# The third activation sum at the entry of the block products on GpSimd, the gate product ahead of the root, the final tiles stored in halves

## Chip, core and metric

One core of a Trainium2 chip. The metric is the device time of one execution of the whole program in microseconds, as the median of several runs. TensorE is PE in the profile, its weight load PEld, VectorE is DVE, ScalarE ACT, GpSimd POOL, SyncE SP.

## What is computed

Two layers of a diffusion backbone over 128 context tokens and 512 latent tokens, width 1024, all in float32. Cut to what matters here:

```python
def _conv_ffn(h, w_up, conv_w, conv_b, w_down):
    u = h @ w_up                                   # 1024 -> 2 * 2816
    up = jnp.pad(u, ((0, 0), (pad, pad), (0, 0)))
    u = sum(up[:, i:i + T] * conv_w[i] for i in range(CONV_W)) + conv_b
    a, gate = jnp.split(u, 2, axis=-1)
    return (jax.nn.silu(gate) * a) @ w_down

def _layer(x, cond, mixer, ...):
    sh1, sc1, ga1, sh2, sc2, ga2 = _modulation(cond, ada_w, ada_b)
    h = _rmsnorm(x, g_pre_mix) * (1.0 + sc1) + sh1
    mixed, side = mixer(_split_proj(h, w_in))
    x = x + ga1 * _rmsnorm(mixed @ w_out, g_post_mix)
    h = _rmsnorm(x, g_pre_ffn) * (1.0 + sc2) + sh2
    x = x + ga2 * _rmsnorm(_conv_ffn(h, w_up, conv_w, conv_b, w_down), g_post_ffn)
    return x, side
```

`mixer` is retention plus attention over the 640 tokens; the change does not touch it. The outputs are x after both layers, and cached keys, values and states.

## The kernel before

The program is written by hand, one stream of instructions per engine, with semaphores between them; nothing is scheduled by a tool, so the order in the code of each engine is the order on the chip. Work of a layer: input projection, retention and attention, output projection, a turn (residual, norm, modulation), up projection with convolution, down projection, and a turn into the next layer. The residual x lies in SBUF as five tiles of 128 tokens by 1024.

**Three products for one.** Each matrix is held as a rounded high part and a low part (`w_hi`, `w_lo`, `aT_hi`, `aT_lo`), and each product is three matmuls: high by low, low by high, high by high. ACT makes a high part by a copy, DVE the low part as the difference. The low part therefore always follows the high part and reads two tensors of SBUF.

**The up projection.** Weights stream from HBM in slots of 128x1024 (`raw`). The first two column pairs (of 22) are made plainly: `up_opening` (lines 2461 to 2476; its last pass, L2475, reads `aT_lo` of the last tile) and `up_product` (lines 2448 to 2459). The other 20 pairs use seven products of half-size blocks in the place of eight (`block_product`, matmuls on lines 2597 to 2599), which needs sums of blocks of the activations and of the weights. The activation sums are made once in each layer, at the entry, in `s_sum` (three buffers of 128x1288):

- first sum, `h_part(1,0) + h_part(1,1)`: DVE, L1680, at the end of `turn_ffn`
- second, the first less `h_part(0,0)`: DVE, L1990
- third, `h_part(0,0) - h_part(1,0)`: DVE, L1991
- fourth, `h_part(0,1)` less the second: GpSimd, L684

`s_high` on ACT (L1238) splits each sum and `s_low` on DVE (L1938) takes its low part. GpSimd makes the weight sums of each pair (`first_sum` L649, `second_sum` L653, `third_sum` L660, `fourth_sum` L664) and the product with the gate (`gated`, L669). In DVE's stream the entry goes on with the convolution of the plain columns (`column_conv`, L1925 to L1931, from PSUM), low parts of weight blocks (`block_low`, L1942), and the sums that put the block products together: `first_with_sixth` L1953, `with_seventh` L1958, `gate_late` L1963 (waits for the fourth product of a pair), `gate_sum` L1967. The sixth product of a pair waits for its `block_low` and for `first_with_sixth`. Pairs are done in turn in a loop on each engine, two to an iteration; `nth(i, e)` counts them.

**The end of a tile.** `post_tile` (lines 1625 to 1642) adds the normed projection to x, tile by tile, in both turns of a layer, 20 times in all. Left and right half of the columns differ: the left half's product with the gates is made in `first_half` (L1730) before, the right half comes from PSUM. ACT has squared and summed the tile (`tile_squares`, L908, which counts `y_sq`) and then takes the root (L913, `post_std`). DVE then does

```python
                dve.wait_ge(post_std, at(post_std, layer, i + 1))
                dve.reciprocal(rstd[:, tt:tt + 1], std[:, tt:tt + 1]).then_inc(post_rstd, 1)
                # left half, L1637: x = y * rstd + x
                # right half, L1639: zt = psum * rstd * gate
                dve.tensor_tensor(x[:, tt, W:D], x[:, tt, W:D], zt[:], ALU.add).then_inc(x_done, 1)
```

After the last layer SP stores each tile as one DMA of 128x1024 (L589) when `x_done` counts it, and the program ends when all have landed.

## Time and profile before

| | |
|---|---|
| median of 3 runs | 1603.74 us (1601.09 to 1604.45) |
| span of the profiled execution (first to last instruction) | 1601.0 us |
| PE busy | 1575.8 us, 98% |
| PE weight load busy | 1389.2 us, 87% |
| DVE busy | 1275.6 us, 80% |
| ACT busy | 794.1 us, 50% |
| GpSimd busy | 379.2 us, 24% |
| granted TensorE clock, mean | 0.998 |
| HBM | 121 GB/s over the span |

The profile is of one execution, with a span of 1601.0 us; the profiler gives no other time for it, so this span is the execution's own time here, next to the 1601.09 us of the fastest run. A share of busy time is a mean over stages. Consecutive instructions of DVE and ACT overlap by some 0.08 us in the records: the next starts before the last one's end. A duration includes the time in which an instruction has been issued but is held up at a port. Idle time before an instruction stands in brackets with what ended it. Layer 0 and layer 1 run the same code about 780 us apart.

### The profile page before, as it was taken

The page shows a single profiled execution, that of the slowest core. Times are in us where ns is not written, and L with a number is a line of the kernel's source. Part 1 is how long each engine was busy: PE and PEld are TensorE (multiplying, and loading weights), DVE is VectorE, ACT ScalarE, POOL GpSimd, SP SyncE. Part 2 cuts the span into 40 slices and gives each one's busy share as a digit, 9 for nine tenths or more (in the row PEclk, how much of TensorE's full clock was granted, in tenths as well). Part 3 has the DMA queues.
Part 4 walks back from the last instruction along what each step waited for, and adds up shares of the span by engine and source line. Part 5 has one row for each costly group of instructions (what it writes and reads, how often), then busy time and mean ns, then how long its engine had stood idle before and what let it go on. Part 6 is the DMA issues. An engine that isn't in the chain of part 4 may idle for free.

```text
span 1601.0 us, 28310 instructions
## 1 busy us (share of the span) xinstructions
PE 1575.8 (98%) x9688; PEld 1389.2 (87%) x9688; DVE 1275.6 (80%) x2255; ACT 794.1 (50%) x1483; POOL 379.2 (24%) x302
## 2 busy tenths in 40 slices
PE   8999999999999999999999999999999999999998
PEld 6788898689999999888878889967899999998886
DVE  7876677968999999966669556987689999998575
ACT  5433235638655565533383323274766565563333
POOL 0031033001455455200000400700035455541000
PEclk9999999999999999999999999999999999999999
DMA  9343265361222222454414414736312222335451
GB/s 369 122 132 111 74 222 179 95 168 55 66 81 89 79 92 79 148 168 158 152 40 145 138 54 134 260 107 146 79 64 82 80 91 79 92 92 178 125 184 66
DMA packets 65494, 195.04 MB, mean 122 GB/s; under 512 B 15361, under 2 KB 16769, under 8 KB 65153
## 3 DMA queue, kind: packets, MB, share of 16 engines
q1 hardware_dynamic: 50114, 175.54, 35.1%
q10 hardware_dynamic: 15296, 18.39, 3.5%
q8 instruction: 53, 0.87, 0.3%
q14 instruction: 31, 0.25, 0.1%
HBM read 187.05 MB, written 6.85 MB: 121 GB/s over the span
## 4 chain that ended last, share of the span: by engine, by line
PE 84%; DVE 7%; issue 2%; ACT 2%; DMA 1%; ACTq 1%; DVEq 0%; SPq 0%
PE bank L2087 14%; PE bank L2088 13%; PE bank L2089 13%; PE bank L2597 10%; PE bank L2599 10%; PE bank L2598 10%; DMA raw<-in_stream 1%; PE bank L2393 1%; PE bank L2457 1%; PE bank L2455 1%; PE bank L2453 1%; PE bank L2380 1%; PE bank L2109 1%; DVE w_lo L1354 1%; PE bank L2277 1%
## 5 line engine op out<-in xcount | busy, mean ns | idle before, releaser
L778 ACT ACTIVATE w_hi<-raw 128x1024 fp32r<-128x1024 f32 (+1 forms) x120 | 123.1, 1029 | 389.0 <-PE bank L2089 325.1
L1354 DVE TENSOR_TENSOR w_lo<-raw,w_hi 128x1024 fp32r<-128x1024 f32 (+1 forms) x128 | 156.3, 1228 | 162.4 <-ACT w_hi L778 162.2
L2087 PE MATMUL bank<-w_hi,aT_lo 128*128 128x512 f32 x520 | 210.5, 405 | 2.1 <-DVE aT_lo L1787 2.0
L2088 PE MATMUL bank<-w_lo,aT_hi 128*128 128x512 f32 x520 | 206.0, 396 | 0.0
L2089 PE MATMUL bank<-w_hi,aT_hi 128*128 128x512 f32 x520 | 205.6, 395 | 0.0
L2597 PE MATMUL bank<-aT_hi,w_lo 128*128 128x322 f32 x640 | 199.8, 312 | 4.5 <-DVE u L1953 4.5
L2598 PE MATMUL bank<-aT_lo,w_hi 128*128 128x322 f32 x640 | 199.4, 312 | 0.0
L2599 PE MATMUL bank<-aT_hi,w_hi 128*128 128x322 f32 x640 | 198.6, 310 | 0.0
L1252 ACT ACTIVATE w_hi<-raw 128x512 fp32r<-128x512 f32 x200 | 117.8, 627 | 105.8 <-POOL raw L660 105.8
L2087 PE MATMUL bank<-w_hi,m_lo 128*128 128x512 f32 x400 | 158.5, 396 | 0.0
L2088 PE MATMUL bank<-w_lo,m_hi 128*128 128x512 f32 x400 | 157.3, 393 | 0.0
L2089 PE MATMUL bank<-w_hi,m_hi 128*128 128x512 f32 x400 | 157.2, 393 | 0.0
L1942 DVE TENSOR_TENSOR w_lo<-raw,w_hi 128x512 fp32r<-128x512 f32 x200 | 140.7, 734 | 0.0
L2597 PEld LDWEIGHTS bank<-aT_hi,w_lo 128*128 128x128 f32 x640 | 120.7, 189 | 6.0 <-DVE u L1953 5.0
L2598 PEld LDWEIGHTS bank<-aT_lo,w_hi 128*128 128x128 f32 x640 | 121.3, 190 | 0.0
L2599 PEld LDWEIGHTS bank<-aT_hi,w_hi 128*128 128x128 f32 x640 | 121.3, 190 | 0.0
L2087 PEld LDWEIGHTS bank<-w_hi,aT_lo 128*128 128x128 f32 x520 | 98.2, 189 | 26.5 <-DVE aT_lo L1787 3.4
L2089 PEld LDWEIGHTS bank<-w_hi,aT_hi 128*128 128x128 f32 x520 | 98.4, 189 | 23.3
L2088 PEld LDWEIGHTS bank<-w_lo,aT_hi 128*128 128x128 f32 x520 | 98.4, 189 | 20.8
L649 POOL TENSOR_TENSOR raw<-raw 128x512 f32<-128x512 f32 x40 | 52.6, 1316 | 258.6 <-DVE bank L1983 137.4
L639 POOL TENSOR_TENSOR bias<-bias,masks 128x192 f32<-128x192 f32 (+1 forms) x48 | 59.1, 1269 | 198.0 <-DMA bias<-in_bias 198.0
L2599 PE MATMUL bank<-s_hi,w_hi 128*128 128x322 f32 x320 | 99.8, 312 | 0.0
(287 smaller groups left out, 3865.9 us busy)
## 6 DMA issues: line engine op xcount, KB each, us to landing
raw<-in_stream SPq DMA_DIRECT2D x304, 512.0 KB, 3.6
lead<-in_lead SPq DMA_DIRECT2D x16, 512.0 KB, 10.6
bias<-in_bias ACTq DMA_DIRECT2D x8, 896.0 KB, 10.3
na_v<-vn ACTq DMA_DIRECT2D x2, 1280.0 KB, 5.6
x<-in_xs SPq DMA_DIRECT2D x4, 512.0 KB, 12.4
vt<-na_v ACTq DMA_DIRECT2D x16, 128.0 KB
gb_mix<-gates ACTq DMA_DIRECT2D x2, 1024.0 KB, 6.2
gb_ffn<-gates ACTq DMA_DIRECT2D x8, 256.0 KB, 4.5
```

Of the source, the lines that this page charges most:

```text
L639: i_ = pool.tensor_tensor(part, part, masks[:, m0 * CG:(m0 + n) * CG].rearrange("p (g c) -> p g c", c=CG).unsqueeze(2) .to_broadcast([P, n ...
L649: pool.tensor_tensor(g_, g_, a_, ALU.subtract).then_inc(t1_done, 1)
L778: act.activation(w_hi[:, g % 4, 0:n], raw[:, s % 4, 0:n], ACT.Copy).then_inc(hi_done, 1)
L1252: act.activation(block_of(w_hi, n), block_source(n, e), ACT.Copy).then_inc(blk_hi, 1)
L1354: dve.tensor_tensor(w_lo[:, g % 4, 0:n], raw[:, s % 4, 0:n], w_hi[:, g % 4, 0:n].bitcast(F32), ALU.subtract).then_inc(raw_free[s % 4], 1)
L1942: i_ = dve.tensor_tensor(block_of(w_lo, n), block_source(n, e), block_of(w_hi, n).bitcast(F32), ALU.subtract)
L2087: pe.matmul(out, ll, rh, start=start, stop=False)
L2088: pe.matmul(out, lh, rl, start=False, stop=False)
L2089: return pe.matmul(out, lh, rh, start=False, stop=stop)
L2597: pe.matmul(out, wl, rhs_hi[:, k, :], start=k == 0, stop=False)
L2598: pe.matmul(out, wh, rhs_lo[:, k, :], start=False, stop=False)
L2599: i_ = pe.matmul(out, wh, rhs_hi[:, k, :], start=False, stop=k == HP - 1)
```

## The change

The third activation sum leaves DVE's stream and is made by GpSimd, behind its second weight sum of the second pair and ahead of its third; it counts a semaphore of its own, `s3_done`, for which ACT's third split waits. `s_sum_done` counts three sums instead of four. In `post_tile` the product of the right half with the gates is made before the reciprocal, and the last operation of the right half multiplies by the reciprocal and adds. The left half counts a new semaphore, `x_half`. The final tiles are stored in two DMAs each, the left half after `x_half`, the right half after `x_done`.

```diff
             for tt in range(NT):
-                sp_.wait_ge(x_done, DEPTH * 2 * NT + NT + tt + 1)
                 dst = t["yp"] if tt == 0 else t["ys"][(tt - 1) * P:tt * P, :]
-                sp_.dma_start(dst, x[:, tt, :]).then_inc(y_out, 16)
-            sp_.wait_ge(y_out, 16 * NT)
+                sp_.wait_ge(x_half, at(x_half, DEPTH - 1, NT + tt + 1))
+                sp_.dma_start(dst[:, 0:W], x[:, tt, 0:W]).then_inc(y_out, 16)
+                sp_.wait_ge(x_done, at(x_done, DEPTH - 1, NT + tt + 1))
+                sp_.dma_start(dst[:, W:D], x[:, tt, W:D]).then_inc(y_out, 16)
+            sp_.wait_ge(y_out, 16 * 2 * NT)
...
                 second_sum(1, 1)
+                pool.wait_ge(norm_mod, at(norm_mod, layer, 2 * NT))
+                pool.wait_ge(norm_mod2, at(norm_mod2, layer, 2 * NT))
+                pool.tensor_tensor(s_sum[:, 2], h_part(0, 0), h_part(1, 0), ALU.subtract).then_inc(s3_done, 1)
                 third_sum(1, 0)
                 fourth_sum(1, 0)
-                pool.wait_ge(s_sum_done, at(s_sum_done, layer, 3))
+                pool.wait_ge(s_sum_done, at(s_sum_done, layer, 2))
...
                 def s_high(n):
...
-                    act.wait_ge(s_sum_done, at(s_sum_done, layer, n + 1))
+                    if n == 2:
+                        act.wait_ge(s3_done, at(s3_done, layer, 1))
+                    else:
+                        act.wait_ge(s_sum_done, at(s_sum_done, layer, 3 if n == 3 else n + 1))
...
             def post_tile(w, tt, layer):
...
                 c, i = (0 if tt == 0 else 1), NT * w + tt
+                src = bank[DOWN_BANKS[tt] if w else out_bank[1][tt]][:]
+                if tt:
+                    dve.wait_ge(x_done, at(x_done, layer, i))
+                dve.wait_ge(y_sq, at(y_sq, layer, NT * (2 * w + 1) + tt + 1))
+                dve.tensor_tensor(zt[:], src, gb_ffn[:, c, :] if w else gb_mix[:, c, W:D], ALU.mult).then_inc(post_y, 1)
                 dve.wait_ge(post_std, at(post_std, layer, i + 1))
                 dve.reciprocal(rstd[:, tt:tt + 1], std[:, tt:tt + 1]).then_inc(post_rstd, 1)
                 dve.wait_ge(post_rstd, at(post_rstd, layer, i + 1))
-                if tt:
-                    dve.wait_ge(x_done, at(x_done, layer, i))
-                src = bank[DOWN_BANKS[tt] if w else out_bank[1][tt]][:]
                 dve.scalar_tensor_tensor(x[:, tt, 0:W], y[:, tt, :], rstd[:, tt:tt + 1], x[:, tt, 0:W],
-                                         ALU.mult, ALU.add)
-                dve.scalar_tensor_tensor(zt[:], src, rstd[:, tt:tt + 1], gb_ffn[:, c, :] if w else gb_mix[:, c, W:D],
-                                         ALU.mult, ALU.mult).then_inc(post_y, 1)
+                                         ALU.mult, ALU.add).then_inc(x_half, 1)
                 dve.wait_ge(post_y, at(post_y, layer, i + 1))
-                dve.tensor_tensor(x[:, tt, W:D], x[:, tt, W:D], zt[:], ALU.add).then_inc(x_done, 1)
+                dve.scalar_tensor_tensor(x[:, tt, W:D], zt[:], rstd[:, tt:tt + 1], x[:, tt, W:D],
+                                         ALU.mult, ALU.add).then_inc(x_done, 1)
...
                 dve.tensor_tensor(s_sum[:, 1], s_sum[:, 0], h_part(0, 0), ALU.subtract).then_inc(s_sum_done, 1)
-                dve.tensor_tensor(s_sum[:, 2], h_part(0, 0), h_part(1, 0), ALU.subtract).then_inc(s_sum_done, 1)
                 s_low(1)
```

DVE's stream at the entry of the block products, before (`s_hl` and `s_lo` are the low parts of the sums, `m` and `cvg` the convolution's outputs):

```order
L1680 TENSOR_TENSOR s_sum<-h_all 128x1288 [waits norm_mod2,norm_mod]
L1404 TENSOR_TENSOR aT_lo<-h_all,aT_hi 128x8x128 [waits norm_hi]
L1990 TENSOR_TENSOR s_sum<-s_sum,h_all 128x1288 [waits s_sum_done]
L1991 TENSOR_TENSOR s_sum<-h_all 128x1288
L1938 TENSOR_TENSOR s_hl<-s_sum,s_hl 128x1288 [waits s_hi_done]
L1925 SCALAR_TENSOR_TENSOR m<-bank,par,m 128x386 [waits tap_mid]
```

and with the change, where each line number from here on is higher by 10 or 11:

```order
L1691 TENSOR_TENSOR s_sum<-h_all 128x1288 [waits norm_mod2,norm_mod]
L1414 TENSOR_TENSOR aT_lo<-h_all,aT_hi 128x8x128 [waits norm_hi]
L2001 TENSOR_TENSOR s_sum<-s_sum,h_all 128x1288 [waits s_sum_done]
L1949 TENSOR_TENSOR s_hl<-s_sum,s_hl 128x1288 [waits s_hi_done]
L1936 SCALAR_TENSOR_TENSOR m<-bank,par,m 128x386 [waits tap_mid]
```

The second sum is now followed directly by its low part, which waits for ACT. GpSimd's stream at the same place, before (`raw`, `t_even` and `m` hold weight sums, `m<-m,cvg` is the gate):

```order
L653 TENSOR_TENSOR m<-raw 128x512 [waits t1_done]
L660 TENSOR_TENSOR raw<-t_even,raw 128x512 [waits t2_done,blk_lo]
L664 TENSOR_TENSOR t_even<-t_even,raw 128x512 [waits t3_done]
L684 TENSOR_TENSOR s_sum<-h_all,s_sum 128x1288 [waits blk_lo,s_lo_done,s_sum_done]
L669 TENSOR_TENSOR m<-m,cvg 128x642 [waits silu_done]
```

and with the change:

```order
L657 TENSOR_TENSOR m<-raw 128x512 [waits t1_done]
L685 TENSOR_TENSOR s_sum<-h_all 128x1288 [waits norm_mod2,norm_mod]
L664 TENSOR_TENSOR raw<-t_even,raw 128x512 [waits t2_done,blk_lo]
L668 TENSOR_TENSOR t_even<-t_even,raw 128x512 [waits t3_done]
L691 TENSOR_TENSOR s_sum<-h_all,s_sum 128x1288 [waits blk_lo,s_lo_done,s_sum_done]
L673 TENSOR_TENSOR m<-m,cvg 128x642 [waits silu_done]
```

The third activation sum stands between the second and the third weight sum, ahead of the wait for DVE's low parts (`blk_lo`).

## Rows read from the trace of the kernel before

**Rows 1.** The page, first part: busy us, share of the span, instructions.

```profile
PE 1575.8 (98%) x9688; PEld 1389.2 (87%) x9688; DVE 1275.6 (80%) x2255; ACT 794.1 (50%) x1483; POOL 379.2 (24%) x302
```

**Rows 2.** PE's waits over the whole span: total, times, longest, in us.

```profile
PE bank L2597 <- DVE u L1953: 4.5, 2, 2.3
```

**Rows 3.** PE in time order, layer 0: start, us, then [idle before <-releaser].

```profile
397.78 1.00 PE L2475 MATMUL bank<-aT_lo,w_hi 128*128 128x256 f32 x7
...
416.50 0.41 PE L2597 MATMUL bank<-aT_hi,w_lo 128*128 128x322 f32 x1
...
431.70 0.41 PE L2597 MATMUL bank<-aT_hi,w_lo 128*128 128x322 f32 x1 [2.23 <-DVE u L1953]
```

**Rows 4.** DVE in time order, layer 0; last a window: busy us (instructions) per engine.

```profile
393.43 2.10 DVE L1680 TENSOR_TENSOR s_sum<-h_all 128x1288 f32<-128x1288 f32 x1 [0.24 <-ACT h_all L806]
395.45 1.21 DVE L1404 TENSOR_TENSOR aT_lo<-h_all,aT_hi 128x1024 fp32r<-128x1024 f32 x1
396.58 1.49 DVE L1990 TENSOR_TENSOR s_sum<-s_sum,h_all 128x1288 f32<-128x1288 f32 x1
398.00 1.49 DVE L1991 TENSOR_TENSOR s_sum<-h_all 128x1288 f32<-128x1288 f32 x1
399.42 1.50 DVE L1938 TENSOR_TENSOR s_hl<-s_sum,s_hl 128x1288 fp32r<-128x1288 f32 x1
...
414.75 0.50 DVE L1963 TENSOR_TENSOR bank<-bank,u 128x322 f32<-128x322 f32 x1 [0.73 <-PE bank L2599]
...
415.69 0.68 DVE L1942 TENSOR_TENSOR w_lo<-t_even,w_hi 128x512 fp32r<-128x512 f32 x1
...
416.00:432.00 16.00, 13.74 (x90) 13.00 (x89) 15.92 (x29) 7.71 (x14) 6.99 (x6) 1.00 0.37 109
```

**Rows 5.** GpSimd in time order, layer 0, the same stretch.

```profile
392.88 1.29 POOL L653 TENSOR_TENSOR m<-raw 128x512 f32<-128x512 f32 x1
...
411.44 2.74 POOL L684 TENSOR_TENSOR s_sum<-h_all,s_sum 128x1288 f32<-128x1288 f32 x1 [4.74 <-DVE w_lo L1942]
414.15 1.57 POOL L669 TENSOR_TENSOR m<-m,cvg 128x642 f32<-128x642 f32 x1
```

**Rows 6.** ACT in time order, layer 0: the splits of L1990's and L1991's sums.

```profile
398.11 1.28 ACT L1238 ACTIVATE s_hl<-s_sum 128x1288 fp32r<-128x1288 f32 x1 [1.20 <-DVE s_sum L1990]
...
402.85 1.27 ACT L1238 ACTIVATE s_hi<-s_sum 128x1288 fp32r<-128x1288 f32 x1
```

**Rows 7.** One GpSimd instruction beside unbroken DVE work, end of layer 0's block products.

```profile
665.50 4.33 POOL L669 TENSOR_TENSOR m<-m,cvg 128x642 f32<-128x642 f32 x1 [8.44 <-ACT cvg L1213]
...
664.56 1.55 DVE L1987 TENSOR_TENSOR m_lo<-m,m_hi 128x642 fp32r<-128x642 f32 x2
666.04 2.35 DVE L1354 TENSOR_TENSOR w_lo<-raw,w_hi 128x1024 fp32r<-128x1024 f32 x2
668.31 2.94 DVE L1987 TENSOR_TENSOR m_lo<-m,m_hi 128x642 fp32r<-128x642 f32 x2
```

**Rows 8.** Each layer's long wait: us, busy us (instructions) per engine, then clock, DMA share, GB/s.

```profile
1209.80:1215.20 5.40, 3.20 (x12) 3.20 (x13) 5.30 (x10) 1.67 (x3) 2.56 (x2) 0.69 0.28 97
429.50:434.90 5.40, 3.20 (x21) 3.20 (x22) 5.30 (x10) 2.31 (x5) 2.58 (x2) 1.00 0.34 97
```

**Rows 9.** The last tile, layer 1: ACT, then DVE.

```profile
1595.31 0.29 ACT L913 ACTIVATE std<-ssq,base 128x1 f32<-128x1 f32 x1
...
1595.83 0.75 DVE L1637 SCALAR_TENSOR_TENSOR x<-y_ffn,rstd,x 128x512 f32<-128x512 f32 x1
1596.50 0.75 DVE L1639 SCALAR_TENSOR_TENSOR zt<-bank,rstd,gb_ffn 128x512 f32<-128x512 f32 x1
1597.28 0.69 DVE L1642 TENSOR_TENSOR x<-x,zt 128x512 f32<-128x512 f32 x1
```

**Rows 10.** DMA issues by line: count, KB each, median us to landing.

```profile
out_ys<-x SPq DMA_DIRECT2D x4, 512.0 KB, 2.6
...
out_nv<-vn ACTq DMA_DIRECT2D x2, 256.0 KB, 2.2
```

More of the change, by code:

```diff
@@ L388, in build @@
         post_y = counted("post_y", 2 * NT)
+        x_half = counted("x_half", 2 * NT)
         x_done = counted("x_done", 2 * NT, 2 * NT)
@@ L398, in build @@
         pad_done = counted("pad_done", 1)
-        s_sum_done = counted("s_sum_done", 4)
+        s_sum_done = counted("s_sum_done", 3)
+        s3_done = counted("s3_done", 1)
         s_hi_done = counted("s_hi_done", 4)
```

## The prediction

> **What bounds the kernel now.** I read the page's first part, then the waits of PE, then the stretches in which PE waits. PE is busy for 98% of the 1601.0 us span [rows 1], so a saving on another engine counts only where PE waits for it, or after PE's last product. The longest wait of PE inside the layers is for DVE's L1953, once in each layer, 4.5 us together [rows 2]. It lies at the second pair of block products: in layer 0 PE starts again at 431.70, after 2.23 us idle [rows 3]. That looks like the place where relieving DVE at the entry should pay, so the chain behind it has to be followed back. DVE works without a break from L1963 at 414.75 up to that restart (15.92 busy us in 416 to 432), but L1963 itself came after 0.73 us of idling for a product of PE [rows 4]. DVE was early there. The 17 us of DVE work that end the long wait are tied at their head to PE's own position, and the sum that is removed (398.00) lies ahead of that tie.
>
> **Part 1, the third sum goes from DVE to GpSimd, in each layer.** Removed from DVE: L1991, 1.49 us, 1.42 from its start to the next start [rows 4]. DVE does not get this back even locally. Its next instruction, L1938, is the low part of the second sum and needs ACT's split of it, which runs from 398.11 to 399.39 [rows 6]; L1938 starts at 399.42 [rows 4]. L1991 filled just this hole, and without it DVE idles from 398.07 to 399.42. Gain: 0.
>
> Added on GpSimd: one instruction of 128x1288 like L684, 2.74 us [rows 5]. GpSimd is free from 394.17 (392.88 + 1.29), and its two new waits are over when L1680 starts (393.43, it has the same two), so the instruction is issued near 394.25. When does it run? GpSimd and DVE keep each other out when both read SBUF. L1680 lasted 2.10 us beside GpSimd's L653, where L1990, of the same size, lasted 1.49 [rows 4], so it really began near 394.05. In the other direction L669, which takes 1.57 [rows 5], took 4.33 us at 665.50: DVE ran L1987 twice and L1354 twice without a gap, 664.56 to 668.39; GpSimd came in when that row broke and ended at 669.83, and DVE's next pair lasted 2.94 where the pair before lasted 1.55 [rows 7]. The Trainium skill's page "SBUF — State Buffer" (section "SBUF: two separate sides") states an exclusive lock for a whole instruction, against DVE operations with two SBUF inputs; by that rule moving a sum to GpSimd costs DVE time instead of saving it. The trace agrees: L1680 lost 0.61 us.
>
> Put into the entry: DVE's L1680, L1404 and L1990 follow each other without a gap up to 398.07 [rows 4], so GpSimd waits for the hole, gets in near 397.95 and ends near 400.7. L1938 is ready at 399.42 and begins near 400.55: DVE is **1.1 us late**. The slack of 0.73 at L1963 takes most of it; L1963 starts 0.4 late, at 415.15. But GpSimd, which follows DVE's low parts, is late by the full 1.1: L684 runs from 412.55 to 415.3 and L669 from there to 416.85, where before L669 ended at 415.72, just as DVE's L1942 (415.69) began [rows 4, 5]. Now L1942, with two SBUF inputs, arrives at 416.1, must let L669 finish, begins at 416.7 and ends at 417.4 instead of 416.37. The sixth block product waits for it: before it started at 416.50, right behind it [rows 3], now at 417.5. PE is **1.0 us late**, and so is DVE's unbroken work up to L1953. The long wait keeps its length and ends 1.0 later, and nothing after it in the layer is a wait of PE that could give the time back. Two layers: **+2.0 us**. Bounds per layer: 0, if GpSimd's work meets only DVE work on PSUM (rival 1), and +2.6, if it gets in sooner (rival 3).
>
> ACT's third split, which now waits for GpSimd, started at 402.85 behind other work [rows 6]; a sum ready at 400.7 is in time. Behind the new instruction on GpSimd stand only its third and fourth weight sums, which wait for DVE's low parts anyway.
>
> **Part 2, the gate product ahead of the root, all 20 tiles.** DVE has as many operations as before. In the turns between the stages I take 0: the list of PE's waits, whose longest entry is in [rows 2], names no x tile, and the transposes that read x stand at fixed places in PE's work, which is what covers them. Without that cover the gain would be that of the end, below. There nothing covers it. The last tile's square sum was ready when ACT's root started at 1595.31, so the gate product can start then. Before, x was complete at 1597.28 + 0.69 = 1597.97, 2.66 us after that point. Now: 0.67 for the gate product (at most that of L1639, which does one factor more), 0.23 for the reciprocal (1595.83 less the root's end 1595.60), 0.67 to the second multiply-add (1595.83 to 1596.50), 0.75 for it: 2.32 [rows 9]. Gain **0.34 us**.
>
> **Part 3, halves.** The last store carries 256 KB instead of 512. The 512 KB stores of x land 2.6 us after their issue, the 256 KB store of vn, also 2 KB a row, 2.2 [rows 10]. Gain **0.4 us**, if the first half, issued 0.67 sooner, is out of the way. Bounds: a gain of 1.3, were the landing in proportion to the bytes, and a loss of 0.8 (rival 4); I take the row of the same size. The skill's page "SBUF — State Buffer" (section "The DMA setup-cost knee") speaks against splitting: each transfer pays some 2 us whatever its size, so one should coalesce. By its fit, as an estimate, 512 KB would take 3.2 us and 256 KB 2.6, and the sum would gain 0.6 here. The trace's 2.6 and 2.2 decide.
>
> **Sum:** +2.0 − 0.34 − 0.4 = +1.26 us on the profiled execution, 1601.0 to 1602.3. That execution is at the fast end of the runs shown (1601.09 to 1604.45); against their median I expect 1603.74 + 1.26 = **1605.0 us**. A change under 0.2% (3.2 us) is about what a measurement of this kernel can't tell from none.
>
> **Rivals.**
> 1. *GpSimd's sum costs nothing.* It would have to be over before L1938 is ready, or be short enough that the slack of 0.73 takes everything. Against it: 2.74 us for the shape and a hole of 1.35. Only the end counts: −0.74, 1603.0. Chance 0.25.
> 2. *DVE's lead shortens the long wait* by 1.42 in both layers: −2.84 − 0.74 = −3.6, 1600.1. For it: L1953 is what PE waits for [rows 2]. Against it: the 0.73 idle at 414.75 [rows 4], where any lead ends. Chance 0.05.
> 3. *GpSimd gets in between L1680 and L1404*, the slower side. GpSimd's instruction has waited since 394.25 and may come in at the change from one DVE instruction to the next. It would run from 395.4 to 398.2 and L1404 from there to 399.4 instead of ending at 396.66. PE's L2475 reads L1404's result at 397.78 [rows 3] and would wait 1.6 us; behind it DVE is late against PE by the same 1.1 as in the forecast, which adds the 1.0. That is 2.6 per layer: 5.2 − 0.74 = +4.5, 1608.2. Against it: between 664.56 and 668.39 GpSimd never got in [rows 7]. It decides if the new instruction ends before 399. Chance 0.13.
> 4. *The halves land one after the other*: the first issued at 1597.0, twice 2.2 from there is 1601.4, against 1600.6 before (1598.0 + 2.6). +2.0 + 0.8 = +2.8, 1606.5. Against it: a longer store than the half lands in 2.6 [rows 10]. Chance 0.02.
> 5. *The clock.* A wait of the same length left the granted clock at 1.00 in layer 0 and at 0.69 over the stretch in layer 1, which means part of it at 1.2 GHz: 12 matmuls instead of 21 in 5.4 us, 9 at 0.15 = 1.4 us [rows 8]. With PE idle in more pieces layer 0 may lose it too: 1605.0 + 1.4 = 1606.4. Chance 0.07.
>
> **How the numbers follow.** The forecast has what is left, 0.48. Faster by over 0.2% (under 1600.5): rival 2 and a little of the spread of the runs around rival 1, 0.06. Slower (over 1607.0): rival 3 and some of rivals 4 and 5, 0.15. Within: 0.79. The range goes from rival 1 less 1.8, half the 3.4 us over which the runs shown spread, to 1607.2; it leaves out rival 2, most of rival 3 and the tails of the runs, 2 in 10.
>
> **What would show it.** GpSimd's new instruction starts near 394.3, shows over 5 us, its wait for the ports included, and ends near 400.7; L1938 behind it ends 1.1 us later than before; the low part of the sixth weight block, right behind the gate sum, lasts 1.2 instead of 0.68; PE's restart after the long wait is at about 432.7. In the last tile x is complete 2.3 us after the last root starts, and the last store lands in 2.2. The forecast is wrong if the new instruction ends before 399.4, if PE waits at the last pass of the first up products, or if the long wait is shorter than 2 us.

## The result and the profile after

1605.23 us after the change, median of 21 runs (1603.19 to 1609.97), beside 1603.55 before (21 runs). The ratio is 1.0016, 95% interval 1.0009 to 1.0022, that is 1.4 to 3.5 us slower, 2.6 in the middle; the two medians lie 1.7 us apart. The span of the profiled execution went from 1601.0 to 1603.2 us. Every run whose span is on record took 1.7 to 1.9 us longer than its span (the profiled one of the change 1605.07 us), so the profiled execution of before, with its 1601.0, was a run of about 1602.8 us and not one at the fast end.

PE's share on the page is that of [rows 1]:

```profile
PE 1574.9 (98%) x9688; PEld 1387.8 (87%) x9688; DVE 1276.4 (80%) x2253; ACT 793.2 (49%) x1483; POOL 386.7 (24%) x304
```

The waits of PE after the change (line, what was waited for: us in total, times, longest us). Line numbers are 10 or 11 higher than before.

```profile
PE bank L2607 <- DVE u L1964: 4.5, 2, 2.3
...
PE bank L2485 <- DVE aT_lo L1414: 1.8, 2, 0.9
PE bank L2607 <- DVE w_lo L1953: 1.8, 2, 0.9
```

The long wait of [rows 2] is there as before. Two new ones stand beside it, each once in each layer: the last opening pass waits for the low part of the last operand, and the sixth block product for the low part of its weight block. Where they come from is seen in layer 0, DVE first, then GpSimd, then PE (timeline: start, us, idle before in brackets):

```profile
394.03 1.95 DVE L1691 TENSOR_TENSOR s_sum<-h_all 128x1288 f32<-128x1288 f32 x1 [0.24 <-ACT h_all L813]
395.90 3.50 DVE L1414 TENSOR_TENSOR aT_lo<-h_all,aT_hi 128x1024 fp32r<-128x1024 f32 x1
399.32 1.49 DVE L2001 TENSOR_TENSOR s_sum<-s_sum,h_all 128x1288 f32<-128x1288 f32 x1
402.16 1.50 DVE L1949 TENSOR_TENSOR s_hl<-s_sum,s_hl 128x1288 fp32r<-128x1288 f32 x1 [1.35 <-ACT s_hl L1248]
...
416.76 0.50 DVE L1974 TENSOR_TENSOR bank<-bank,u 128x322 f32<-128x322 f32 x1
...
417.71 1.30 DVE L1953 TENSOR_TENSOR w_lo<-t_even,w_hi 128x512 fp32r<-128x512 f32 x1
```

```profile
394.58 3.73 POOL L685 TENSOR_TENSOR s_sum<-h_all 128x1288 f32<-128x1288 f32 x1
...
416.89 1.57 POOL L673 TENSOR_TENSOR m<-m,cvg 128x642 f32<-128x642 f32 x1
```

```profile
399.45 0.74 PE L2485 MATMUL bank<-aT_lo,w_hi 128*128 128x256 f32 x4 [0.91 <-DVE aT_lo L1414]
...
419.14 0.41 PE L2607 MATMUL bank<-aT_hi,w_lo 128*128 128x322 f32 x1 [0.90 <-DVE w_lo L1953]
...
434.34 0.42 PE L2607 MATMUL bank<-aT_hi,w_lo 128*128 128x322 f32 x1 [2.23 <-DVE u L1964]
```

GpSimd's new sum was issued at 394.58, beside DVE's first sum, waited for its end (394.03 + 1.95 = 395.98), and ran until 394.58 + 3.73 = 398.31. DVE's low part L1414, ready at 395.90, took 3.50 us where it had taken 1.21 [rows 4]: it began when GpSimd had finished. PE, which reads that low part, restarted at 399.45 after 0.91 idle. Later, GpSimd's gated product (416.89 to 418.46) and DVE's low part of the sixth weight block (417.71) meet: 1.30 us instead of 0.68, and PE waits 0.90. From the start of DVE's first sum to PE's restart after the long wait it was 393.43 to 431.70, 38.27 us [rows 3, 4]; now it is 394.03 to 434.34, 40.31 us: **2.04 us more**. In layer 1 the same two points are 2.06 us further apart. DVE's idle 0.73 us ahead of the gate (L1963 in [rows 4]) is gone (L1974, 416.76).

The end of the program: ACT's last root, DVE's last tile, SP's stores, and the landing times (KB, median us from issue to landing).

```profile
1598.47 0.29 ACT L920 ACTIVATE std<-ssq,base 128x1 f32<-128x1 f32 x1
...
1598.54 0.69 DVE L1645 TENSOR_TENSOR zt<-bank,gb_ffn 128x512 f32<-128x512 f32 x1 [0.62 <-ACT sq_ffn L915]
...
1600.00 0.74 DVE L1652 SCALAR_TENSOR_TENSOR x<-zt,rstd,x 128x512 f32<-128x512 f32 x1
...
1600.77 0.33 SPq L593 DMA_DIRECT2D out_ys<-x  x1
```

```profile
out_ys<-x SPq DMA_DIRECT2D x8, 256.0 KB, 2.0
```

x is complete at 1600.00 + 0.74 = 1600.74, 2.27 us after the root's start (2.66 before [rows 9]); the span ends 2.46 us after that (3.03 before: 1601.0 less 1597.97). Together 0.96 us less. The two profiled spans can be added up: 0.6 us that this execution was late ahead of the entry, + 2.04 + 2.06, less 0.96, less 1.4 for a stretch at 1.2 GHz that this execution did not have in layer 1 (granted clock 1.00 there) and the one of before had [rows 8]: +2.3, against 2.2. Without the clock and the early offset the change costs 4.1 − 0.96 = 3.1 us, inside the measured 1.4 to 3.5 (why the medians show less is told under the clock, at the end).

### The profile page after: what moved, and what is told of

It is laid out like the page before. It is cut to its first block, busy times and chain, and to the rows that moved or that the text cites. A ratio compares the mean times of both kernels' runs of the same rounds, so it can differ in the third digit from the quotient of the medians.

```text
span 1603.2 us, 28317 instructions
## 1 busy us (share of the span) xinstructions
PE 1574.9 (98%) x9688; PEld 1387.8 (87%) x9688; DVE 1276.4 (80%) x2253; ACT 793.2 (49%) x1483; POOL 386.7 (24%) x304
## 4 chain that ended last, share of the span: by engine, by line
PE 82%; DVE 9%; issue 2%; ACT 2%; DMA 1%; ACTq 1%; DVEq 0%; SPq 0%
PE bank L2097 14%; PE bank L2098 13%; PE bank L2099 13%; PE bank L2607 10%; PE bank L2609 9%; PE bank L2608 9%; DMA raw<-in_stream 1%; DVE w_lo L1953 1%; PE bank L2403 1%; PE bank L2390 1%; PE bank L2119 1%; PE bank L2287 1%; DVE w_lo L1364 1%; DVE ada_sq L1375 1%; ACTq L877 1%
```

## The experiments

Two theories stood against each other. **A**: GpSimd gets its turn at the next change from one DVE instruction to the next, which puts its 2.3 us ahead of the low part that PE waits for; DVE's chain from there to the long wait is 2.0 us later in each layer. **B**: part 1 costs 1.0 us a layer, as forecast, and the rest of the shift comes from the other parts or from the clock. For each run the table gives what its profile shows between the start of DVE's first sum and PE's restart after the long wait in layer 0 (38.27 before; layer 1 agreed within 0.04 everywhere), what that and its tail make of two layers, and the difference that was timed (ratio less 1, times 1603.6 us, with the interval).

| run | sum to restart, us | less before | tail | worked out | timed |
|---|---|---|---|---|---|
| the change | 40.31 | +2.04 | −0.96 | +3.1 | +2.6 (1.4 to 3.5) |
| e1_sum_only | 40.47 | +2.20 | 0 | +4.4 | +3.7 (2.2 to 5.0) |
| e2_ends_only | 38.26 | 0 | −0.96 | −1.0 | −1.1 (−2.6 to +0.3) |
| e3_sum_in_hole | 39.13 | +0.86 | −0.96 | +0.8 | −0.2 (−1.6 to +1.3) |
| e4_sum_after_first | 40.30 | +2.03 | −0.96 | +3.1 | +1.9 (0.3 to 3.4) |
| e5_low_first | 40.57 | +2.30 | −0.96 | +3.6 | +2.4 (1.0 to 4.0) |
| e6_low_ahead | 37.91 | −0.36 | −0.96 | −1.7 | −2.9 (−4.3 to −1.3) |
| e11, the same kernel | 37.92 | −0.35 | −0.96 | −1.7 | −1.4 (−2.9 to 0) |
| e7_split_and_low_ahead | 38.84 | +0.57 | −0.96 | +0.2 | −0.2 (−1.6 to +1.3) |

In e5 the first sum stands elsewhere, so its number starts 0.24 us behind DVE's last modulation, as the first sum does in the others. The timings alone can't tell neighbouring rows of this table apart; what does is the traces, where these distances come out the same in both layers.

**e1_sum_only.** The kernel before with the first of the three parts alone: `s_sum[:, 2]` on GpSimd, `post_tile` and the stores as before.

> The kernel before with part 1 of the change alone. Theory A (GpSimd gets in between DVE's first sum and the low part of the last operand, and PE then waits 0.9 us at the last opening pass and 0.9 us more at the sixth block product, in each layer): L1953 of before starts its wait 2.0 us later in each layer, PE shows two new waits of 0.9 us per layer, the new instruction on GpSimd lasts about 3.7 us and ends near 398.3 of a trace, and the time is 4.0 us over that of before (ratio 1.0025), or 2.6 over it if before lost the clock for 1.4 us in most of its runs. Theory B (the price on record, 1.0 us per layer, is right and the rest of the profile's shift is from something else in the change): 2.0 us over before (1.0012). In both, the last x is complete 2.66 us after the start of the last root, as before.

1607.56 us, ratio 1.0023 (1.0014 to 1.0031). The new waits of PE:

```profile
PE bank L2481 <- DVE aT_lo L1411: 2.1, 2, 1.1
...
PE bank L2603 <- DVE w_lo L1949: 1.8, 2, 0.9
```

and the low part of the last operand on DVE:

```profile
395.61 3.50 DVE L1411 TENSOR_TENSOR aT_lo<-h_all,aT_hi 128x1024 fp32r<-128x1024 f32 x1
```

Both new waits and the 3.50 us of the low part are there with part 1 alone. Theory B's 1.0012 lies outside the interval. Part 1 is the whole loss. It is 0.16 us a layer larger here than in the change, since DVE's first sum lasted 2.09 us instead of 1.95 beside GpSimd's weight sum.

**e2_ends_only** (and once more as e12_ends_again, beside e11). Parts 2 and 3 alone:

```diff
-                pool.tensor_tensor(s_sum[:, 2], h_part(0, 0), h_part(1, 0), ALU.subtract).then_inc(s3_done, 1)
...
                 dve.tensor_tensor(s_sum[:, 1], s_sum[:, 0], h_part(0, 0), ALU.subtract).then_inc(s_sum_done, 1)
+                dve.tensor_tensor(s_sum[:, 2], h_part(0, 0), h_part(1, 0), ALU.subtract).then_inc(s_sum_done, 1)
```

> The changed kernel with the third sum back on DVE: parts 2 and 3 alone. Theory A: no new wait of PE in the layers, since the gate product ahead of the root touches nothing that PE waits for; the tail is shorter by the 0.96 us seen after the change (0.39 from the order, 0.57 from the halves), ratio 0.9994. Theory B (the turns between the stages gain or lose too): the difference in time is not that of the tail, a gain over 1.5 us or a loss, and a wait for an x tile or a transpose stands in PE's list.

> Parts 2 and 3 alone once more: 0.96 us under before (ratio 0.9994), 0.7 us over the kernel with the low part ahead.

1602.78 and 1602.75 us, both 0.9993 (0.9984 to 1.0002). No wait of PE is new, and the tail is the shorter one. As expected by A; on time alone it is not told from no change.

**e8_halves_only and e10_gate_product_only.** The kernel before with part 3 alone and with part 2 alone.

> The kernel before with part 3 alone: final tiles stored in halves, the gate product behind the root as before. If the halves account for the 0.57 us by which the last landing was nearer to the last x: x complete 2.66 us after the start of the last root as before, the end of the span 2.4 to 2.5 us behind x complete instead of 3.03, time 0.6 us under before. If the shorter tail needs the order of part 2 too: end of the span 3.0 us behind x complete and the time of before.

> The kernel before with part 2 alone. If the two parts of the tail are independent: x complete 2.27 us after the start of the last root (2.66 before), the end of the span 3.0 us behind x complete as before, no new wait of PE in the turns between the stages, time 0.4 us under before (1603.4). If the gate product ahead of the root costs something in the turns (DVE busy with it when it could have run something that PE waits for): a new or longer wait of PE for an x tile, a transpose or an operand in the turns, and a time at or above that of before.

e8: 1601.94 us, 0.9993 (0.9984 to 1.0002); e10: 1603.25 us, 0.9999 (0.9990 to 1.0008). In the traces, last tile of e8, then of e10:

```profile
1594.07 0.29 ACT L916 ACTIVATE std<-ssq,base 128x1 f32<-128x1 f32 x1
...
1596.04 0.69 DVE L1645 TENSOR_TENSOR x<-x,zt 128x512 f32<-128x512 f32 x1
```

```profile
1596.38 0.29 ACT L913 ACTIVATE std<-ssq,base 128x1 f32<-128x1 f32 x1
...
1597.91 0.75 DVE L1642 SCALAR_TENSOR_TENSOR x<-zt,rstd,x 128x512 f32<-128x512 f32 x1
```

e8: x complete at 1596.73, 2.66 us after the root, and the span (1599.2) ends 2.47 after that. e10: 1598.66, 2.28 after the root, and the span (1601.7) ends 3.04 after that. So the order of part 2 gives 0.38 and the halves give 0.56; together 0.94, against the 0.96 of the change. Neither adds a wait in the turns.

**e3_sum_in_hole.** The changed kernel, with GpSimd's sum made to wait for DVE's second sum:

```diff
-                pool.wait_ge(norm_mod, at(norm_mod, layer, 2 * NT))
-                pool.wait_ge(norm_mod2, at(norm_mod2, layer, 2 * NT))
+                pool.wait_ge(s_sum_done, at(s_sum_done, layer, 2))
```

> The changed kernel, but GpSimd's sum waits for the second sum too, so that it can't start before DVE's hole. This is the mechanism that the prediction took. Theory A: the low part of the last operand lasts 1.3 us again, PE's wait at the last opening pass is gone, the new instruction lasts 2.7 us in the hole and ends near 400.9, the low part of the second sum starts 1.1 us late, and PE still waits about 1.0 us at the sixth block product: 1.0 us per layer less than the change, so 2.0 us faster than the change and 1 us slower than before (ratio 1.0006). Theory B (PE's lateness comes from the sixth product alone, whatever stands at the last opening pass): same time as the change, ratio 1.0016.

1603.38 us, 0.9999 (0.9990 to 1.0008); DVE, GpSimd and PE in layer 0:

```profile
394.53 1.22 DVE L1413 TENSOR_TENSOR aT_lo<-h_all,aT_hi 128x1024 fp32r<-128x1024 f32 x1
...
398.50 2.57 DVE L1948 TENSOR_TENSOR s_hl<-s_sum,s_hl 128x1288 fp32r<-128x1288 f32 x1 [1.35 <-ACT s_hl L1247]
...
415.13 1.31 DVE L1952 TENSOR_TENSOR w_lo<-t_even,w_hi 128x512 fp32r<-128x512 f32 x1
```

```profile
397.23 2.48 POOL L684 TENSOR_TENSOR s_sum<-h_all 128x1288 f32<-128x1288 f32 x1 [3.98 <-DVE s_sum L2000]
...
416.58 0.41 PE L2606 MATMUL bank<-aT_hi,w_lo 128*128 128x322 f32 x1 [0.87 <-DVE w_lo L1952]
```

This is the prediction's picture made real: the low part of the last operand takes 1.22 again, GpSimd runs in the hole (2.48), the low part of the second sum is late by 2.57 − 1.50 = 1.07, the low part of the sixth weight block lasts 1.31, and PE waits 0.87 there and nowhere else that is new. The price is 0.86 a layer, where the prediction had 1.0. The expectation's theory B, the time of the change (1.0016), lies outside the interval. The time itself fits 1.0006 as well as no loss.

**e4_sum_after_first.** The same edit with the value 1 in the place of 2, so that the sum is issued while DVE is already at the low part of the last operand:

```diff
-                pool.wait_ge(norm_mod, at(norm_mod, layer, 2 * NT))
-                pool.wait_ge(norm_mod2, at(norm_mod2, layer, 2 * NT))
+                pool.wait_ge(s_sum_done, at(s_sum_done, layer, 1))
```

> The changed kernel, but GpSimd's sum waits for the first sum, so that it is issued when the low part of the last operand has already begun on DVE. It asks whether an instruction of GpSimd that waits gets in at each change from one DVE instruction to the next. If it always does: the low part of the last operand lasts 1.3 us, the second sum behind it lasts over 3 us, the new instruction ends near 399.5, ACT's split of the second sum starts 2 us late and so does its low part on DVE, PE has no wait at the last opening pass, and the time is 1 to 3 us over before. If it gets in only at some changes (as it did not between the two weight products in the first pass of the layer): it runs in the hole, the second sum lasts 1.5 us and the profile is that of the run in which it waits for the second sum.

1606.07 us, 1.0012 (1.0002 to 1.0021). DVE, then GpSimd:

```profile
394.80 1.21 DVE L1413 TENSOR_TENSOR aT_lo<-h_all,aT_hi 128x1024 fp32r<-128x1024 f32 x1
395.93 3.77 DVE L2000 TENSOR_TENSOR s_sum<-s_sum,h_all 128x1288 f32<-128x1288 f32 x1
```

```profile
394.95 3.39 POOL L684 TENSOR_TENSOR s_sum<-h_all 128x1288 f32<-128x1288 f32 x1 [1.43 <-DVE s_sum L1690]
```

GpSimd got in at this change too: it waited until the low part ended (396.01), ran until 398.34, and the second sum lasted 3.77. PE had no wait at the last opening pass, and was late at the sixth product by 1.81 instead: the restart after the long wait stands at 40.30 us, as in the change (40.31). Theory A, in its form "at each change".

**e5_low_first.** The changed kernel with the low part ahead of the first sum in DVE's stream:

```diff
-                dve.tensor_tensor(s_sum[:, 0], h_part(1, 0), h_part(1, 1), ALU.add).then_inc(s_sum_done, 1)
                 low(1, 4, layer)
+                dve.tensor_tensor(s_sum[:, 0], h_part(1, 0), h_part(1, 1), ALU.add).then_inc(s_sum_done, 1)
```

> The changed kernel, but the low part of the last operand stands ahead of the first sum on DVE. Theory A (the end of DVE's entry work decides, not the wait at the last opening pass): PE's wait of 0.9 us at the last opening pass is gone, but GpSimd's sum now gets in ahead of the first sum, the second sum ends about 0.7 us later than after the change, and PE's wait at the sixth block product grows from 0.9 to 2.5 us; the time is 0 to 1.5 us over that of the change (1605.2 to 1606.7). Theory B (the two waits of PE add up, each for itself): the sixth block product waits 0.9 us as after the change, and the time is 1.8 us under that of the change, 1603.4.

1605.81 us, 1.0015 (1.0006 to 1.0025). DVE and PE in layer 0:

```profile
393.27 2.92 DVE L1414 TENSOR_TENSOR aT_lo<-h_all,aT_hi 128x1024 fp32r<-128x1024 f32 x1 [1.44 <-ACT aT_hi L822]
...
417.44 0.41 PE L2607 MATMUL bank<-aT_hi,w_lo 128*128 128x322 f32 x1 [1.80 <-DVE w_lo L1953]
```

The wait at the last opening pass was gone, the one at the sixth product 1.80 us, the restart 0.26 later than with the change. The expectation was right on who decides (DVE's chain, not that wait) and wrong on the detail: the low part still waits for ACT's high part there, so GpSimd got in while DVE idled, the low part lasted 2.92, and the wait grew to 1.80, not 2.5. Theory B's 1603.4 lies below the interval (1604.6 to 1607.6).

**e6_low_ahead** (and e11_low_ahead_again). Parts 2 and 3, and the low part of the sixth weight block ahead of the gate instructions, where DVE idled for PE:

```diff
                 with_seventh(1, 0)
+                block_low(5, 1, 0)
                 gate_late(1, 0)
                 gate_sum(1, 0)
-                block_low(5, 1, 0)
```

> Parts 2 and 3 alone, and in the second pair the low part of the sixth weight block stands ahead of the gate instructions, in the 0.73 us in which DVE idled for PE. If the idle time is free for it, PE's long wait is 0.6 us shorter in each layer and the time is 1.2 us under that of parts 2 and 3 alone (1601.6). If it meets GpSimd's gated product, which begins about then and keeps DVE out for 1.57 us, the gate sum is up to 0.8 us late and the time is the same or up to 1 us longer (1602.8 to 1603.8). If DVE's low part gets in between GpSimd's fourth sum and its gated product, the gated product is 0.6 us late, meets the low part of the seventh weight block instead, and the time stays within 0.5 us of 1602.8.

> The kernel with parts 2 and 3 and the sixth weight block's low part ahead of the gate instructions once more, beside parts 2 and 3 alone on the same chip. Its trace showed DVE 0.36 us earlier at the long wait than before, in the first layer, with the wait as long as ever: 0.7 us for two layers, so 1.7 us under before together with the tail (ratio 0.9989). If the 2.8 us of its first timing are real, something is missing in this sum, and the ratio is 0.9982 again.

1600.90 us, 0.9982 (0.9973 to 0.9992), and 1601.53 us, 0.9991 (0.9982 to 1.0000). DVE, then GpSimd and PE, in layer 0:

```profile
413.97 0.68 DVE L1946 TENSOR_TENSOR w_lo<-t_even,w_hi 128x512 fp32r<-128x512 f32 x1
...
415.73 0.92 DVE L1946 TENSOR_TENSOR w_lo<-raw,w_hi 128x512 fp32r<-128x512 f32 x1
```

```profile
414.05 2.05 POOL L672 TENSOR_TENSOR m<-m,cvg 128x642 f32<-128x642 f32 x1
...
431.37 0.41 PE L2601 MATMUL bank<-aT_hi,w_lo 128*128 128x322 f32 x1 [2.23 <-DVE u L1957]
```

The low part (413.97) fills DVE's idle time and moves everything behind it up by 0.6; it keeps the gated product waiting (2.05 instead of 1.57), which gives 0.24 of that back at the next low part (0.92 instead of 0.68). What remains is 0.36 a layer, and the long wait is as long as ever (2.23), since PE comes to it 0.36 earlier too. It is the third case of the expectation (DVE gets in between GpSimd's fourth sum and its gated product, which then meets the next low part), with a little more gained than the 0.5 it allowed, and the gain isn't the wait's. The 2.9 us of the first timing did not repeat; 1.7 worked out from the traces lies in both intervals. This version is the best of the study: faster than before in the first timing, while the interval of the second reaches 1.0000.

**e7_split_and_low_ahead.** 192 of the 322 columns of the third sum are made by DVE before the last tile's low part, and the low parts of the sixth and seventh weight blocks both stand ahead of the gate (`SJ` is 192, `HZ` 322):

```diff
+                dve.wait_ge(norm_mod, at(norm_mod, layer, 2 * NT - 1))
+                dve.tensor_tensor(s_sum[:, 2, :, 0:SJ], h_part(0, 0)[:, :, 0:SJ], h_part(1, 0)[:, :, 0:SJ], ALU.subtract)
                 low(1, 3, layer)
...
-                dve.tensor_tensor(s_sum[:, 2], h_part(0, 0), h_part(1, 0), ALU.subtract).then_inc(s_sum_done, 1)
+                dve.tensor_tensor(s_sum[:, 2, :, SJ:HZ], h_part(0, 0)[:, :, SJ:HZ], h_part(1, 0)[:, :, SJ:HZ], ALU.subtract).then_inc(s_sum_done, 1)
...
+                block_low(5, 1, 0)
+                block_low(6, 1, 0)
                 gate_late(1, 0)
                 gate_sum(1, 0)
-                block_low(5, 1, 0)
-                block_low(6, 1, 0)
```

> Parts 2 and 3 alone, and in each layer 192 of 322 columns of DVE's third sum are made in the time in which DVE idles before the last tile of the entry, and the low parts of the sixth and seventh weight blocks stand ahead of the gate instructions. It asks whether relieving DVE behind the tie to PE's position shortens the long wait, where relieving it ahead of the tie alone did not. If the low parts meet nothing of GpSimd or get in ahead of its gated product: the long wait of 2.3 us is 1.0 to 1.2 us shorter in each layer and the time is about 1600.6, 3.2 us under the kernel before (ratio 0.9980). If they wait for the gated product: no gain or a loss of up to 1 us against parts 2 and 3 alone (1602.8 to 1604).

1603.15 us, 0.9999 (0.9990 to 1.0008). DVE at the entry and ahead of the gate:

```profile
397.32 0.69 DVE L1998 TENSOR_TENSOR s_sum<-h_all 128x520 f32<-128x520 f32 x1
398.74 1.50 DVE L1945 TENSOR_TENSOR s_hl<-s_sum,s_hl 128x1288 fp32r<-128x1288 f32 x1 [0.73 <-ACT s_hl L1242]
...
413.99 2.08 DVE L1949 TENSOR_TENSOR w_lo<-raw,w_hi 128x512 fp32r<-128x512 f32 x1
```

Two things are seen. The third sum's rest takes 0.69 instead of 1.49 (397.32), and DVE idles 0.73 behind it for ACT's split: 0.8 us less work there, and the low part starts 5.86 us behind the start of the first sum, as it does in e2. That is the prediction's "Gain: 0" at this place, measured. And the second low part (413.99) meets the gated product: 2.08 instead of 0.68, the gate is late, PE waits 0.85 us more in each layer (for L1945, the low part of the fourth sum), and the restart comes 0.57 later than before: the second case of the expectation. So e7 does not answer its own question, whether less DVE work behind the tie shortens the long wait.

**e9_gated_behind_lows.** e6 with GpSimd's gated product of the pair loop held until the first low parts of the pair are done:

```diff
                         second_sum(i + 1, e)
+                        pool.wait_ge(blk_lo, at(blk_lo, layer, 5 * nth(i + 1, e) + 2))
                         gated(pair_of(i, e) - 1, 1 - e)
```

> Parts 2 and 3 with the sixth weight block's low part ahead of the gate instructions, and in the pair loop GpSimd's gated product waits, as its third weight sum does, for the first low parts of the pair, so that it can't keep DVE out of the first of them (1.28 instead of 0.68 us, right ahead of PE's long wait). If the long wait ends with this row of DVE instructions, the first low part lasts 0.7 us and the long wait is 0.6 us shorter in each layer: 1.2 us under the same kernel without this edit. Rival: the later third and fourth weight sums, 1.6 us later, meet DVE's low parts or keep PE waiting at the sixth and seventh block products in some of the ten pairs of a layer; then the time is the same or up to 3 us longer.

1649.46 us, 1.0293 (1.0279 to 1.0307). The wait of PE that grew:

```profile
PE bank L2602 <- DVE u L1958: 38.3, 36, 1.6
```

DVE and PE behind the entry in layer 0:

```profile
427.89 0.68 DVE L1947 TENSOR_TENSOR w_lo<-raw,w_hi 128x512 fp32r<-128x512 f32 x1
...
433.57 2.35 DVE L1947 TENSOR_TENSOR w_lo<-raw,w_hi 128x512 fp32r<-128x512 f32 x3 [1.39 <-ACT w_hi L1256]
...
430.23 0.42 PE L2602 MATMUL bank<-aT_hi,w_lo 128*128 128x322 f32 x1 [1.63 <-DVE u L1958]
```

The place that was aimed at came out as expected: the first low part lasts 0.68, the long wait 1.63 instead of 2.23. The rival took it back many times over: the third and fourth weight sums are 1.6 us later, ACT splits them later, DVE idles 1.39 for that (433.57), and PE now waits 0.8 to 1.3 us in nearly every later pair of both layers (36 such waits, 38.3 us, with the two at the entry; 2 of 2.1 us for L1972 in the last pairs), and is itself busy 9.9 us longer (1583.2 instead of the 1573.3 of e6; why is open). Less the 4.5 us of e6's own long waits, these add up to 47.9 of the 48.5 us by which the span is longer than that of e6. The pair loop pays for one wait at its entry.

## Why the prediction was right, and where it was not

The time, 1605.0 forecast and 1605.23 measured, and the sign were right. The mechanism was not, and the closeness of the two times is in good part luck. As a difference the forecast was too small: +1.26, below the measured 1.4 to 3.5, and 3.1 by the traces. The loss was 2.1 too small and the gain at the end 0.2, and what helped to hide this is that the changed kernel's runs had the higher clock more often than runs of before do (below, under the clock). The base of 1603.74 us was 0.2 above the later median of before as well. Two of the three signs by which the prediction wanted to be called wrong came true: the new instruction ended at 398.31, before 399.4, and PE waited at the last pass of the first up products (0.91 us). The third, a long wait under 2 us, did not.

- **"GpSimd waits for the hole": the step that failed.** The prediction took DVE's unbroken row L1680, L1404, L1990 as closed to GpSimd, from the one place where GpSimd had been held through two changes (L669, 4.33 us [rows 7]). In the change, in e1 and in e4 it came in at the next change each time. Rival 3 had this mechanism and its test (the new instruction ends before 399; it ended at 398.31) at a chance of 0.13. The trace held evidence that the prediction did not use. The same pattern stands in the trace after, DVE and then GpSimd in a stretch of layer 0:

```profile
239.91 1.61 DVE L1381 CUSTOM_DVE_ANT_0 raw<-raw,cond,par 128x1024 f32<-128x1024 f32 x1
...
241.46 1.74 DVE L1364 TENSOR_TENSOR w_lo<-raw,w_hi 128x1024 fp32r<-128x1024 f32 x1
...
238.86 6.34 POOL L643 TENSOR_TENSOR bias<-bias,masks 128x192 f32<-128x192 f32 x4
```

  Four GpSimd instructions of 128x192 in 6.34 us (6.34 us in the trace of before too, from 238.40), 1.58 each, where the shortest of this line lasts 0.59; and each DVE instruction beside them 1.61 to 1.74, where L1381's shortest of this form lasts 1.27. Here the two engines take turns, one instruction each. [Rows 7] is an exception, and it is still one after the change (668.12, 4.33 us).
- **The price of part 1, +1.0 a layer: measured +2.04.** e3 shows that the forecast's own mechanism was priced well (0.86 for 1.0, with 1.07 for the 1.1 at the second sum's low part). Rival 3 had 2.6: 1.6 at the last opening pass and 1.0 behind it. Measured: 399.45 instead of 397.78 [rows 3], less the 0.6 by which this execution was late, is 1.07, and 0.97 more by the long wait. Its 1.6 was too much since GpSimd's sum needs 2.33 us (395.98 to 398.31), not the 2.74 of a sum beside other work [rows 5].
- **"DVE does not get this back even locally": right.** The hole is there (402.16, 1.35 idle), and e7 shows it from the other side.
- **"The slack of 0.73 takes most of it; GpSimd, late by the full amount, meets DVE's L1942": right** in the change and in e3, 1.30 and 1.31 instead of 0.68, PE 0.90 and 0.87 late there, long wait unchanged at 2.2 to 2.3. After the change the slack was all used.
- **Part 2, −0.34: measured −0.38** (e10). The gate product took 0.69, and the next step began sooner.
- **Part 3, −0.4: measured −0.56** (e8). 256 KB landed in 2.0 us, not the 2.2 of the other store of that size. The weighed estimate from the Trainium skill's page "SBUF — State Buffer" gave 0.6 for the gain, by 3.2 and 2.6 us; the difference is right and both durations are too long (2.6 and 2.0 measured). That page's advice to coalesce is given for transfers that bound the time; following it here would have cost these 0.56 us, since only the last transfer counts and the one before it is out of its way.
- **The rivals.** Rival 2 (a lead of DVE shortens the long wait) is out: the wait is 2.2 to 2.3 us in the change and in e1 to e3, e6 and e7 (layer 0), whatever DVE does ahead of it. Only e9, which took a collision out of the DVE work right ahead of that wait's end, shortened it by DVE's doing (in layer 1 of e4 and e5 it was short because PE itself was late, see below). Rival 4 is out by e8.
- **Rival 5, the clock,** was not a cost of the change: its profile has 1.00 in both layers, and its runs had the higher clock more often than those of before (below).

## What to carry to other kernels

A sum moved to GpSimd is not free because GpSimd is idle: beside DVE instructions that read two tensors of SBUF it may get its turn at the next change of DVE's instruction, and then the DVE instruction that comes after pays nearly its whole length (2.3 us of 2.33 here). Ask which instruction that is and who waits for it; a wait of GpSimd's instruction for the right semaphore chooses it (e3 and the change differ in that alone, by 1.2 us a layer). Price the later turn too, since [rows 7] and e9 show that GpSimd is not always let in at the next change. And before work is taken off an engine, look for the first idle time behind it: what lay ahead of that was worth nothing here (e7), while filling the idle time itself (e6) gained 0.36 us a layer.

## What the runs showed of the hardware

- **Who gets the ports.** The Trainium skill's page "SBUF — State Buffer" (section "SBUF: two separate sides") has the exclusive lock, which all collisions here agree with. Who is next was for the runs to show. GpSimd's third sum came in at the next change in the change, in e1 and in e4. The gated product of [rows 7] did not: it was held through two changes, in both layers of all traces but that of e9 (4.32 to 4.34 us). In e9, issued at the same point of the same row of DVE (0.94 us after the first pair of low parts began), it was held through five, in both layers; here GpSimd and DVE in layer 0:

```profile
687.86 6.94 POOL L672 TENSOR_TENSOR m<-m,cvg 128x642 f32<-128x642 f32 x1 [8.44 <-ACT cvg L1217]
```

```profile
686.92 1.56 DVE L1992 TENSOR_TENSOR m_lo<-m,m_hi 128x642 fp32r<-128x642 f32 x2
688.39 2.36 DVE L1358 TENSOR_TENSOR w_lo<-raw,w_hi 128x1024 fp32r<-128x1024 f32 x2
690.66 1.56 DVE L1992 TENSOR_TENSOR m_lo<-m,m_hi 128x642 fp32r<-128x642 f32 x2
...
693.28 2.60 DVE L1375 CUSTOM_DVE_ANT_0 raw<-raw,cond 128x1024 f32<-128x1024 f32 x1
```

  DVE's pairs of low parts last 1.56, 2.36 and 1.56 us here, where in [rows 7] the third pair lasts 2.94; the delayed instruction is L1375, 2.60 us instead of 1.22. So "at the next change" is what happened at this kernel's entry and in the stretch near 240 us, and not a rule. What decides which change lets GpSimd in was not found.
- **The clock falls in some executions and not in others, at the same wait.** The windows of e6 and of e11, which are one kernel (PE busy, count, granted clock, DMA share, GB/s):

```profile
397.00:440.00 43.00, 40.77 (x291) 1.00 0.20 62
1170.00:1222.00 52.00, 49.71 (x349) 1.00 0.18 55
```

```profile
397.00:440.00 43.00, 40.75 (x279) 0.96 0.21 62
1170.00:1222.00 52.00, 49.72 (x338) 0.97 0.17 53
```

  0.96 and 0.97 mean that part of the stretch ran at 1.2 GHz. Over the 14 profiles of this study (before, after, 12 runs) that was so in layer 0 in 6 and in layer 1 in 9, among them kernels whose waits are those of before. In each of these 15 cases the slow part lies at the restart after the long wait, or within 7 us behind it; in layer 1 of e4 and e5 it lies behind the wait of 1.8 us instead. One such fall costs about 1.4 us [rows 8], which is a good part of the 2 to 7 us over which the runs of a kernel spread. In e4 the stretch behind the 1.79 us wait of layer 1 ran slow, and the long wait behind it was 0.97 us instead of 2.25: PE's loss was hidden in a wait that was there anyway, and the restart came at the same place. In e5 it was the same (0.95).
- **The mix of clocks moves a median.** By the granted clock of a whole run, 13 of the changed kernel's 21 runs had 0.999, and only 10 of the 95 runs of the kernel before that were timed beside the experiments; 57 of these had 0.997, where the changed kernel had 4. At the same clock the changed kernel's mean is 2.8 us longer at 0.999 (1604.71 against 1601.95), 3.2 at 0.998 and 3.4 at 0.997 (1607.51 against 1604.15), close to the 3.1 that the traces give and more than the 1.7 between the medians. These groups are small and were timed at different times, and the clocks of the 21 runs of before that stand beside the change are not known. Why the changed kernel's runs kept the clock more often, with more waits of PE in them, is open.
